# Seven block products for each pair of tiles of a large projection, with one job order for each engine

### What is the reference?

```python
u = layer_norm(x) * (1 + scale[:, None, :]) + shift[:, None, :]
proj = u @ w_in
z, xbc, dt_raw, sc_b, sc_c, sc_x, sc_g = jnp.split(proj, [...], axis=-1)
xbc = jax.nn.silu(causal_depthwise_conv(xbc, conv_ssm_w, conv_ssm_b))
xs, bm, cm = jnp.split(xbc, [...], axis=-1)
y = ssd_chunked_scan(xh * dt[..., None], dt * a_head, bm, cm)
y = (y + d_skip * xh) * silu(z)             # then an RMS norm in 8 groups
y_a = y @ w_branch_a
y_b = (silu(sc_g) * sc_b * causal_depthwise_conv(sc_c * sc_x, conv_sc_w)) @ w_branch_b
g_a, g_b = jnp.split(sigmoid(u @ w_gate + b_gate), 2, axis=-1)
out = layer_norm(DN_ALPHA * x + gate * ((g_a * y_a + g_b * y_b) @ w_out), ln_g, ln_b)
```

### What was edited?

Tiles 0 and 1 stay as they were. Tiles 2p and 2p+1, p from 1 to 11, are now one block product: the weights as 2 x 2 blocks (tile, half of K) of 512 x 128, `u` as 2 x 2 blocks (half of K, half of the rows) of 512 x 512. Strassen's seven products M1 to M7 of 12 matmuls each take the place of eight. Their operands of `u` are seven arrays, four of them sums or differences, formed once, with high and low parts of their own (`u_sum`, `u_sum_lo`); the sums of weights are formed in place for each pair by VectorE (`add_weights`), between the splits that read the blocks. A bank copy by ScalarE (`snap`) and seven steps of VectorE (c11 to c21) combine the products into the four banks. The weights are split in pieces of 512 columns; the low part of every second piece of Z, WA, SG, SB and GT is computed by VectorE, and those low parts overwrite the raw weights. `u_own` holds the parts of the own rows. The dt projection moves into the opening, where `u` is formed. All SG, SB and GT blocks and the gate modulation (mod) stand after the last pair. Each engine, and the DMA queue of SyncE, has a written order of its own. 

```diff
@@ -67,71 +67,190 @@
-RAW, RING = 3, 5
-TAIL_RAW = 8
-TAIL_EARLY = 4
-AHEAD = RING - 1
-CV = 2
+PIECES = 11
+TAIL_PIECES = 4
+RAWS = 3
+TAIL_RAWS = 8
+PAIRS = 12
+STEPS = 7
...
+PRODUCTS = {1: ((0, 0), 0), 2: ((0, 1), 4), 3: ((0, 1), 1), 4: ((1, 1), 6), 5: ((1, 0), 3), 6: ((0, 0), 5), 7: ((1, 0), 2)}
+
+SUMS_FOR = {1: 0, 2: 0, 3: 3, 4: 0, 5: 1, 6: 2, 7: 4}
+N_OPERANDS = 7
+SUMS_BY_POOL = (3, 6)
...
+def product_bank(p, m):
+
+
+    return {1: (0, 1), 2: (0, 0), 3: (0, 1), 4: (1, 0), 5: (1, 1), 6: (1, 0) if p == 1 else (0, 1), 7: (1, 0)}[m]
...
+PE_ORDER = order("""
+first:0 SCC:0 dtT:0 SCX:0 C:0 M:1.1 M:1.2 T:0 M:1.3 M:1.6 SCC:1 M:1.5 decay:0 SCX:1 M:1.7 Z:0.0 T:1 M:1.4 Z:0.1 C:1
+M:2.1 T:2 M:2.2 A:0 Z:0.2 Z:0.3 M:2.6 state:0 SCC:2 M:2.5 y:0 M:2.3 T:3 M:2.7 SCX:2 M:2.4 yT:0 SCC:3 M:3.1 T:4 WA:0
+M:3.2 A:1 WA:1 M:3.6 C:2 M:3.5 T:5 M:3.3 state:1 M:3.7 Z:1.0 M:3.4 y:1 M:4.1 T:6 M:4.2 yT:1 SCX:3 M:4.6 Z:1.1 M:4.5 T:7
+WA:2 M:4.3 WA:3 M:4.7 Z:1.2 M:4.4 C:3 M:5.1 T:8 M:5.2 A:2 Z:1.3 M:5.6 state:2 M:5.5 y:2 M:5.3 T:9 M:5.7 SCC:4 M:5.4 yT:2
+SCX:4 M:6.1 T:10 WA:4 M:6.2 A:3 WA:5 M:6.6 C:4 M:6.5 T:11 M:6.3 state:3 M:6.7 Z:2.0 M:6.4 y:3 M:7.1 T:12 M:7.2 yT:3
+SCC:5 M:7.6 Z:2.1 M:7.5 T:13 WA:6 M:7.3 WA:7 M:7.7 Z:2.2 M:7.4 C:5 M:8.1 T:14 M:8.2 A:4 Z:2.3 M:8.6 state:4 M:8.5 y:4
...
+A:7 SG:1 state:7 qT:0 SB:1 y:7 GT:0 qT:1 yT:7 GT:2 WB:0 GT:1 gate:0 WB:1 GT:3 WB:2 WA:14 WB:3 mT:0 WA:15 WO:0 mT:1 WO:2
+WO:1 WO:3
+""")
...
+DVE_ORDER = order("""
+sum:1.1 UL:0.2 UL:1.2 conv:0.1 dt:0 conv:0.2 sum:1.2 conv:0.3 sum:1.3 conv:1.1 dt:1 conv:1.2 SCX:0 conv:1.3 dt:2 dt:3
+C:0 dt:4 sum:1.4 UL:2.2 c11:1 UL:3.2 s6:1 lo:11 u4:1 lo:14 SCX:1 c12:1 u3:1 dt:5 decay:0 conv:2.1 T:1 conv:2.2 sum:2.1
+conv:2.3 sum:2.2 lo:18 c22:1 c21:1 sum:2.3 T:2 lo:20 conv:3.1 c11:2 conv:3.2 sum:2.4 conv:3.3 C:1 s6:2 state:0 sum:3.1
+sum:3.2 u4:2 y:0 c12:2 conv:4.1 u3:2 conv:4.2 lo:28 conv:4.3 SCX:2 yT:0 c22:2 c21:2 lo:31 sum:3.3 T:4 conv:5.1 WA:0
+conv:5.2 c11:3 WA:1 conv:5.3 sum:3.4 s6:3 C:2 lo:37 u4:3 T:5 c12:3 conv:6.1 state:1 conv:6.2 u3:3 conv:6.3 sum:4.1 c22:3
...
+    def u_sum(eng, v, i, done):
+
+
+        k, op = i
+        u_ready(eng, k)
+        u_ready(eng, 4 + k)
+        if op == 3:
+            v.tensor_tensor(uf[k][:, 3, 1, :], u_f(k, 1), u_f(k, 0), ALU.subtract).then_inc(done, 1)
+            return
+        if op == 2:
+            eng.wait_ge(streamed, K_ORDER.index(k) + 1)
+            v.tensor_tensor(uf[k][:, 2, 1, :], u_f(4 + k, 1), u_f(k, 1), ALU.subtract).then_inc(done, 1)
+            return
+        wait_u_lo(eng, K_ORDER.index(k + 4 * (op - 5)))
+        eng.wait_ge(uwin_s, K_ORDER.index(k + 4 * (op - 5)) + 1)
+        wait_u_sum(eng, (k, 2))
+        if op == 5:
+            wait_u_sum(eng, (k, 3))
+            v.tensor_tensor(uf[k][:, 5, 1, :], uf[k][:, 2, 1, :], u_f(k, 0), ALU.add).then_inc(done, 1)
+        else:
+            wait_u_sum(eng, (k, 5))
+            v.tensor_tensor(uf[k][:, 6, 1, :], uf[k][:, 5, 1, :], u_f(4 + k, 0), ALU.subtract).then_inc(done, 1)
+
+    def u_sum_lo(eng, v, i, done):
+
+        k, op = i
...
+                elif kind == "snap":
+                    of, half = product_bank(i, 1)
+                    wait_used(act, ("M", (i, 1)))
+                    if i > 1:
+                        act.wait_ge(str_s, steps(i - 1, 4))
+                    a_.copy(snap[:, 0, :], pair[of][:, HALF * half:HALF * (half + 1)]).then_inc(snap_s, 1)
...
+            def add_weights(p, step):
+
+
+                dst, first, second, op = {1: ((1, 0), (1, 0), (1, 1), ALU.add), 2: ((0, 0), (1, 0), (0, 0), ALU.subtract),
+                                          3: ((0, 1), (0, 1), (0, 0), ALU.subtract),
+                                          4: ((1, 0), (1, 1), (0, 0), ALU.subtract)}[step]
+                if step == 1:
+                    dve.wait_ge(pair_in[1], 16 * (p + 1))
+                else:
+                    dve.wait_ge(pair_in[0], 16 * (p + 1))
+                    wait_lo(dve, slot[("M", (p, {2: 1, 3: 2, 4: 5}[step]))])
+                    dve.wait_ge(sum_s, 4 * (p - 1) + step - 1)
+                v.tensor_tensor(raw_pair[:, dst[0], dst[1], :], raw_pair[:, first[0], first[1], :],
+                                raw_pair[:, second[0], second[1], :], op).then_inc(sum_s, 1)
+
...
+                elif kind == "c11":
+
+                    dve.wait_ge(snap_s, i)
+                    wait_used(dve, ("M", (i, 2)))
+                    v.tensor_tensor(pair[0][:, 0:HALF], pair[0][:, 0:HALF], snap[:, 0, :], ALU.add).then_inc(str_s, 1)
+                elif kind == "s6":
+
+                    of, half = product_bank(i, 6)
+                    wait_used(dve, ("M", (i, 6)))
+                    v.tensor_tensor(snap[:, 1, :], pair[of][:, HALF * half:HALF * (half + 1)], snap[:, 0, :], ALU.add
+                                    ).then_inc(str_s, 1)
+                elif kind == "u4":
+
+                    wait_used(dve, ("M", (i, 5)))
+                    dve.wait_ge(str_s, steps(i, 2))
+                    v.tensor_tensor(snap[:, 0, :], pair[1][:, HALF:SEQ], snap[:, 1, :], ALU.add).then_inc(str_s, 1)
+                elif kind == "c12":
+
+                    wait_used(dve, ("M", (i, 3)))
+                    dve.wait_ge(str_s, steps(i, 3))
+                    v.tensor_tensor(pair[0][:, HALF:SEQ], pair[0][:, HALF:SEQ], snap[:, 0, :], ALU.add).then_inc(str_s, 1)
+                elif kind == "u3":
+
+                    wait_used(dve, ("M", (i, 7)))
+                    v.tensor_tensor(snap[:, 1, :], pair[1][:, 0:HALF], snap[:, 1, :], ALU.add).then_inc(str_s, 1)
+                elif kind == "c22":
+
+                    dve.wait_ge(str_s, steps(i, 5))
+                    v.tensor_tensor(pair[1][:, HALF:SEQ], pair[1][:, HALF:SEQ], snap[:, 1, :], ALU.add).then_inc(str_s, 1)
+                elif kind == "c21":
+
+                    wait_used(dve, ("M", (i, 4)))
+                    v.tensor_tensor(pair[1][:, 0:HALF], snap[:, 1, :], pair[1][:, 0:HALF], ALU.subtract).then_inc(str_s, 1)
...
+                if kind == "M":
+                    p, m = i
+                    op, (of, half) = PRODUCTS[m][1], product_bank(p, m)
                     wait_lo(pe, n)
-                    pe.wait_ge(conv_s, 3 * (i - 1))
...
-                elif kind == "Q":
-                    tile_part(unit[("P", i)], i, 1, range(KT)).then_inc(used, 1)
+                    if m == 1:
+                        pe.wait_ge(conv_s, 3 * (2 * p - 1))
+                    elif m == (3 if p == 1 else 6):
+                        pe.wait_ge(snap_s, p)
+                    elif m == (7 if p == 1 else 3):
+                        pe.wait_ge(str_s, steps(p, 2))
+                    elif m == (6 if p == 1 else 5):
+                        pe.wait_ge(conv_s, 3 * 2 * p)
+                    elif m == 4:
+                        pe.wait_ge(str_s, steps(p, 5))
+                    if p == 1 and op in (3, 5, 6):
+                        pe.wait_ge(ul_pool, UL_POOL.index((3, op)) + 1)
+                    elif p == 1 and op == 2:
+                        pe.wait_ge(ul_vec, UL_VECTOR.index((3, op)) + 1)
+                    for k in range(4):
+                        f = slice(P * k, P * (k + 1))
+                        last = three(pair[of][:, HALF * half:HALF * (half + 1)], part_of(n, 0)[:, f], part_of(n, 1)[:, f],
+                                     u7[k][:, op, 0, :], u7[k][:, op, 1, :], k == 0, k == 3)
+                    last.then_inc(used, 1)
...
-            def tile_part(n, i, h, ks):
-
-                s, hs = n % RING, slice(HALF * h, HALF * (h + 1))
-                for k in ks:
-                    f = slice(P * k, P * (k + 1))
-                    last = three(pair[i % 2][:, hs], w_hi[:, s, f], w_lo[:, s, f], u2[:, 0, k, hs], u2[:, 1, k, hs],
-                                 k == 0, k == KT - 1)
-                return last
...
```

More of the change, by code:

```diff
@@ new lines, with order @@
+K_ORDER = (0, 4, 1, 5, 2, 6, 3, 7)
+STEPS = 7
[5 more added lines that the diff above has]
+    return {1: (0, 1), 2: (0, 0), 3: (0, 1), 4: (1, 0), 5: (1, 1), 6: (1, 0) if p == 1 else (0, 1), 7: (1, 0)}[m]
+def order(text):
+    jobs = []
+    for word in text.split():
+        kind, _, numbers = word.partition(":")
+        i = tuple(int(n) for n in numbers.split("."))
+        jobs.append((kind, i if len(i) > 1 else i[0]))
+    return jobs
@@ L114 @@
+raw:98 raw:99 raw:100 raw:101 raw:102 raw:103
+""")
 WINDOWS = ("C", "SCC", "SCX")
-N_UNITS = {"first": 2, "P": 1, "Z": 4, "SG": 4, "SB": 4, "GT": 4,
-           "WB": 2, "WA": 1, "WO": 2}
+BLOCKS = ("SG", "SB", "GT")
 WHOLE = ("WB", "WO")
-N_TFILLS = {"dt": 2, "dtT": 1, "decay": 1, "T": 2, "A": 1, "state": 1, "y": 1, "yT": 1, "qT": 1, "mT": 1, "gate": 2}
-N_OFILLS = {"C": 1, "SCC": 1, "SCX": 1, "Z": 1, "SG": 1, "SB": 1, "GT": 1, "WB": 1, "WA": 1, "WO": 1}
-def numbered():
[L124 to L134, removed]
+N_SLOTS = {"first": 4, "M": 1, "Z": 2, "WA": 2, "SG": 8, "SB": 8, "GT": 8}
@@ new lines, with o_bank_of @@
```

(156 more changed lines are left out.)

1072 lines of the change are left out of this document (563 added, 509 removed), and 10 rows, old and new, of tables (jobs, own).

### What did one profiled run look like?

The page is one execution under the profiler, slowest core; times in us unless marked ns, Lnnn a source line. Parts: engine busy times, 40 slices in busy tenths (PEclk is TensorE's granted clock), DMA queues, the critical chain, the costliest instruction groups (busy, mean ns, idle before and its releaser), DMA issues.

```text
span 542.6 us, 6992 instructions; the slowest of 8 cores (539.7 to 542.6 us)
## 1 busy us (share of the span) xinstructions
PE 513.3 (95%) x2568; PEld 423.1 (78%) x2568; DVE 261.1 (48%) x403; ACT 231.6 (43%) x309; POOL 298.0 (55%) x427
## 2 busy tenths in 40 slices
PE   2289999999999999999999999999999999999994
PEld 0168689888888888888888888888888888888553
DVE  2889767143426055516424641464244427136635
ACT  0577676534165325434271427142723365245220
POOL 1455554865195757684691479136912585496400
PEclk9999999999999999999999999999999999999999
DMA  8999245555057532953762167234241444338981
GB/s 229 330 331 277 100 113 156 156 194 161 34 163 225 156 120 81 274 188 97 228 197 77 43 228 181 75 108 146 95 156 40 149 111 148 98 116 228 336 289 39
DMA packets 26341, 87.79 MB, mean 162 GB/s; under 512 B 2882, under 2 KB 3138, under 8 KB 26308
## 3 DMA queue, kind: packets, MB, share of 16 engines
q1 hardware_dynamic: 26308, 87.35, 51.7%
HBM read 86.81 MB, written 0.52 MB: 161 GB/s over the span
## 4 chain that ended last, share of the span: by engine, by line
PE 92%; DMA 4%; SPq 1%; DVE 1%; ACT 0%; issue 0%; DVEq 0%; ACTq 0%
PE pair L1089 15%; PE pair L1091 15%; PE pair L1090 15%; PE ows L1239 8%; PE ows L1089 5%; PE ows L1091 5%; PE ows L1090 5%; PE tbs L1294 4%; DMA w_sc<-w_mod 4%; PE tbs L1229 4%; PE ows L1114 3%; PE pair L1150 3%; PE pair L1157 1%; PE ows L1256 1%; PE tbs L1302 1%; PE tbs L1140 1%
## 5 line engine op out<-in xcount | busy, mean ns | idle before, releaser
L677 POOL TENSOR_TENSOR w_lo<-raw,w_hi 128x256 fp32r<-128x256 f32 x344 | 250.8, 767 | 181.8 <-ACT w_hi L504 181.7
L1089 PE MATMUL pair<-u,w_hi 128*128 128x512 f32 x352 | 139.8, 397 | 0.0
L1091 PE MATMUL pair<-u,w_lo 128*128 128x512 f32 x352 | 137.3, 390 | 0.0
L1090 PE MATMUL pair<-u,w_hi 128*128 128x512 f32 x352 | 137.2, 390 | 0.0
L884 DVE SCALAR_TENSOR_TENSOR cv<-pair,par,cv 128x1023 f32<-128x1023 f32 (+2 forms) x72 | 92.0, 1279 | 25.7 <-ACT cv L566 24.0
L504 ACT CAST w_hi<-raw 128x1024 fp32r<-128x1024 f32 x87 | 88.3, 1044 | 30.8 <-DMA raw<-w_units 30.4
L1091 PEld LDWEIGHTS pair<-u,w_lo 128*128 128x128 f32 x352 | 66.1, 188 | 14.0
L1089 PEld LDWEIGHTS pair<-u,w_hi 128*128 128x128 f32 x352 | 66.1, 188 | 13.4 <-issue 0.2
L1090 PEld LDWEIGHTS pair<-u,w_hi 128*128 128x128 f32 x352 | 66.2, 188 | 13.2 <-issue 0.2
L911 DVE TENSOR_TENSOR xw<-tbs,wdec 128x512 f32<-128x512 f32 x32 | 20.6, 686 | 92.0 <-PE tbs L1229 92.0
L576 ACT ACTIVATE cv<-cv 128x1024 f32<-128x1024 f32 x23 | 24.3, 1060 | 81.9 <-DVE cv L884 81.8
(11 more groups left out here) (195 smaller groups left out, 619.2 us busy)
## 6 DMA issues: line engine op xcount, KB each, us to landing
raw<-w_units SPq DMA_DIRECT2D x92, 512.0 KB, 4.3
w_win<-w_windows SPq DMA_DIRECT2D x24, 512.0 KB, 6.1
w_sc<-w_mod SPq DMA_DIRECT2D x16, 512.0 KB, 20.8
raw_tail<-w_units SPq DMA_DIRECT2D x12, 512.0 KB, 10.5
xt<-x SPq DMA_DIRECT2D x8, 512.0 KB, 11.3
wm<-w_mod_gate SPq DMA_DIRECT2D x8, 512.0 KB, 4.6
bg_row<-rows SPq DMA_DIRECT2D x3, 256.0 KB, 6.1
x_own<-x SPq DMA_DIRECT2D x1, 512.0 KB, 9.9
```

What stands on the lines that cost most here:

```text
L677: last = g_.tensor_tensor(lo_unit(n)[:, j, cs], raw_unit(n)[:, j, cs], hi_unit(n)[:, j, cs], ALU.subtract)
L1089: mm(bank, s_hi, m_hi, start=start, stop=False)
L1090: mm(bank, s_hi, m_lo, start=False, stop=False)
L1091: return mm(bank, s_lo, m_hi, start=False, stop=stop)
```

### How fast was the old version?

| | |
|---|---|
| time, median of 3 | 543.44 us (543.0 to 544.94) |
| the profiled execution, span of its slowest core | 542.6 us (cores 539.7 to 542.6) |
| PE, PEld busy | 513.3 us (95%), 423.1 us (78%) |
| DVE, ACT, POOL busy | 261.1 us (48%), 231.6 us (43%), 298.0 us (55%) |
| granted TensorE clock | 9 of 9 in all 40 slices |
| HBM read | 86.81 MB, mean 161 GB/s over the span |
| the chain that ended last | PE 92%, DMA 4% |

### Faster or slower?

New time over old: 1.0217, so slower.

The changed kernel is slower: 1.0217 times the kernel before, 95% interval 1.0177 to 1.0256. Two of its executions took 554.32 and 557.7 us beside a median of 543.97 us; those in which the cores of one die ran at a lower granted clock than the rest are left out here and of every ratio, for all kernels. The profiled execution took 557.7 us, and its cores stand far apart.

A forecast was written before the change was run, and what follows sets the result against it. TensorE was taken to bound the kernel from 80 to 480 us. 543.4 - 29.9 saved + 5 (pairs) + 4 (opening sums) + 4 (transfers at the end) = 526.5 us, between 515 and 540.

The forecast's parts named there:

- The saving: Eleven tile pairs, 80 to 480 us: 132 matmuls fewer at 0.227 us each save 29.9 us, all on the path.
- 13 us for losses: Whole kernel: 5 us of new waits in the pairs, 4 us for operand sums, 4 us for transfers at the end.
- the opening, sized at 4 us: From 45 to 80 us: operand sums with high and low parts fall where VectorE and ScalarE are busy, 4 us more.
- VectorE's 128x512 steps: In the pairs: eleven sums and combining steps at 0.69 us, 7.6 us per pair, 83 us in all.
- The end, sized at 4 us: After the last pair: about 21 MB for SG, SB, GT and gate modulation in some 60 us, 4 us of transfer waits.
- The pairs, sized at 5 us: VectorE's added work makes TensorE wait for banks, 0.3 to 0.7 us per pair, 5 us in all.
- the strongest way to a slower kernel: In the pairs: VectorE holds banks back 2.5 us or more per pair, giving 549 us; chance of slower 0.09.
- Over 80% in a fixed order: In the pairs: VectorE's feared load, about 25 of 30 us, delaying every pair's banks by 2.5 us or more.

The follow-up runs named there:

- run 132: Not a follow-up run: "run" is a verb here; TensorE executes 132 matmuls fewer in the changed kernel, 2436 against 2568.

### Why was the prediction wrong?

**The saving was sized rightly, as far as the runs show.** Seven block products for eight take 132 matmuls off TensorE, which the forecast priced at 29.9 us, and TensorE does run 132 matmuls fewer (2436 against 2568). Taken off the 543.5 us of the kernel before that gives 513.6 us. The changed kernel took 1.0217 times 543.5 us, 555.3 us, so 41.7 us were lost against that; the forecast had 13 us for losses and said 526.5 us.

**The failed step: the opening, sized at 4 us, costs about 15 us. This is the main cause of the measured outcome.** The forecast saw that forming the sums of u, with their high and low parts, falls where VectorE and ScalarE are busy, and put 4 us on it. With the forming of these sums left out, and nothing else, the kernel took 0.9943 times the time before, 540.4 us, 14.9 us less than the changed kernel: without that work the change would have been a gain. The first product of pair 2 then started 14.4 us earlier as a mean of the cores, so nearly all of the price is paid by that point. From 50 to 130 us TensorE was idle 11.6 us in the changed kernel and 2.1 us without the sums (means of the cores). The traces show three things in it, which no run separates:
- VectorE's chain. The first product of pair 1 waited until 91.4 to 92.8 us for the convolution of tile 0, which on core 6 stood behind nine steps, most of them for sums and low parts; in the run without the sums the product started at 77.7 to 81.1 us. Moving the convolution ahead of the last sums started it at 82.8 to 88.2 us, but the first product of pair 2 then came only 0.5 us earlier as a mean of the cores, so in the opening the work, not its order, is the price.
- VectorE slowed by GpSimd. A 128x512 step with two operands in SBUF took 1.76 us with GpSimd at work on SBUF and 0.68 us without. The forecast priced VectorE's 128x512 steps by one of 0.69 us that reads a PSUM bank. The Trainium skill, "SBUF — State Buffer", section "SBUF: two separate sides", states the rule of an exclusive lock for operations with two SBUF inputs, and by that rule the trace agrees: the convolution steps, with one operand in PSUM, stayed at 1.27 us.
- TensorE's clock. TensorE stood idle up to 8.9 us ahead of 92.8 us, and its granted clock went to half (1.2 GHz of 2.4) for 6.8 to 13.7 us between 50 and 130 us, on all cores; matmuls then started 0.43 us apart in place of 0.23. TensorE was at work for 3.2 to 12.9 us of that time and idle for the rest, so that half of these, 1.6 to 6.5 us with a mean of 3.9, is lost. Without the sums no core fell to the lower level there. The forecast had no term for it.

**The end, sized at 4 us, costs about 10 us, and not for the forecast's reason alone.** The SG, SB and GT blocks, which now stand at the end, were expected to wait for transfers. With 23 of their weight loads (12 MB) left out the kernel took 1.0158 times the time before, 3.2 us less than the changed kernel, and GpSimd's low parts stood on the chain. With those low parts left out, and the loads back, it took 1.0188, which its interval doesn't tell from the changed kernel, and transfers stood on the chain. With both left out, and the sums of u too, it took 0.9769 against the 0.9943 of the run without the sums alone, 9.5 us less. That fits an end at which each stands ready behind the other; no run leaves both out with the sums in place. TensorE's own times in the changed kernel say as much: behind 400 us it was idle 14.0 us as a mean of the cores against 7.1 before, and it worked 6.8 us at half clock, where the kernel before did no work at half clock, so that about 10 us are lost there. From 470 to 500 us transfers ran at 327 GB/s and GpSimd was busy 29.8 of 30 us at once on the slowest core. By this reading the missed term is GpSimd: the forecast counted its load nowhere at the end. One order may add to it: VectorE stood up to 6.05 us at a gate weight that had not landed, ahead of a combining step that TensorE needed. With the gate steps put later the kernel took 1.0171 times the time before, which its interval doesn't tell from the changed kernel.

**The pairs, sized at 5 us and named as the strongest way to a slower kernel, cost no waiting.** From 130 to 400 us TensorE was idle 0.0 to 1.0 us on the cores, with VectorE at 20.5 to 24.1 us of every 30. Over 80% in a fixed order was feared, about 75% was met, and the orders held. So the forecast put the danger in the pairs, and it lay at the two edges: VectorE was busy 29.5 of 30 us from 80 to 110 us, and GpSimd 29.8 of 30 near the end.

**A term that was not forecast: matmuls start further apart.** Between 130 and 430 us consecutive 512-column matmuls, pauses over 0.3 us aside, start 0.2319 us apart in place of 0.2278 on core 6. Over the 1,308 such matmuls of pairs and own-row blocks that is 5.4 us. It is there in every variant of the changed kernel (0.2319 to 0.2321 us), whatever was left out, and in every stretch of 30 us, with VectorE at 21 to 24 us of it on core 6; it is not there in the kernel before with high and low parts placed side by side (0.2276 us, ratio 0.9997). Its cause stays open.

**The account.** Of 41.7 us: 14.9 for the operand sums with the clock behind them, 9.5 for low parts and transfers at the end, 5.4 for the spacing (an estimate), and 5.5 for what stays of a longer opening with the sums, low parts and loads left out (TensorE idle 26.8 us before 130 us, as a mean of the cores, against 21.3). About 6 us are not assigned. Some 2 us of them are spread between the cores, since the slowest one counts: with all three left out it ended 3.5 us above the mean of the cores, against 1.3 us in the kernel before.

### What carries over to other kernels?

A saving in the steady part of a kernel can be eaten up in its opening, if operands have to be formed there: price that work on the chain that releases the first product, engine by engine, and at the duration that it has beside the engines that will run with it, not at its duration alone. Work that is moved to the end has to fit every engine of the end at once; leaving out one of two suspects that are ready at the same time shows little, so leave both out before calling either harmless. High load on a second engine is no danger by itself: in this kernel, at about 75% in a fixed order, it made the matmuls wait 1.0 us at most in 270.

### What did the runs show of the hardware?

- A 128x512 VectorE step with both operands in SBUF took 0.68 us alone and up to 1.8 us with GpSimd reading SBUF; steps of that size with one operand in PSUM took 0.68 to 0.70 us in both cases.
- TensorE's granted clock fell to half (1.2 GHz) within a wait of 8.9 us (at 86.6 us, with the last matmul at 83.9 us, on core 7) and stayed there 10.2 us, 4 us of them after the first product had started at 92.8 us.
- The spacing of the same matmul differed by 2% between two programs (0.2278 and 0.2319 us) at the full granted clock, in every stretch of 30 us between 130 and 430 us; what was left out of the work of VectorE, ScalarE, GpSimd or the transfers did not change it.
- At the end of the kernel the eight cores, with the same program, ended 11.3 us apart in the changed kernel, where transfers ran at 327 GB/s near the end, and 2.9 us apart in the kernel before. That the transfers are the cause is not shown.
